# The end of a decoder block: seven of eight expert sums on the matrix engine, and the norm weight multiplied ahead of the root

## The chip, the cores and the metric

One core of a Trainium2 chip. The metric is the device time of one execution in microseconds, lower is better. The engines of the core are TensorE (PE in the rows, PEld for its weight loads), VectorE (DVE), ScalarE (ACT), GpSimd (POOL) and SyncE (SP, which here only issues transfers).

## The reference

A transformer block of 1,024 tokens (T) by 1,024 columns (D): an adaptive norm, a mixer with a state-space half and an attention half, and then an expert layer in which each token goes to two of 32 experts. The change is in the last lines alone:

```
combine = einsum('tk,tke->te', w, one_hot(flat_idx))     # two weights w per token
hid = silu(gate) * up * combine;  out = einsum('tef,efd->td', hid, w_down)
x = x + g2 * rms_norm(y, post_norm_ffn)
rms_norm(y, g) = y * rsqrt(mean(y*y) + 1e-6) * g
```

So for each token y = w0*e0 + w1*e1, the sum of its two expert rows by their weights, and the output is x2 + G2 * y * rstd(y), where x2 is the residual stream and G2 is the gate g2 multiplied with the norm weight, one row of 1,024 numbers that all tokens share.

## The kernel before

All engines have instruction lists written out by hand, with semaphores between them. The tokens are in NT = 8 tiles of 128 (one token per partition). Some 985 of the 1,030 us are the block up to and with the expert loop, which writes the two unweighted expert rows of every token to a table `y_rows` in the chip's main memory (HBM). What follows, called the ending here, turns that table into the output:

- When the last expert row is stored (`moe_stored`), SyncE issues eight loads of 1 MB, `y_g[t]` with both expert rows of tile t. The residual rows `x2_all` were loaded during the last expert steps.
- Meanwhile VectorE makes `w_diag`, pairs of diagonal matrices that hold the weights of the tiles that TensorE sums.
- The sum y of tiles 1, 2, 3, 5, 6 and 7 (`PE_TILES`) is made by TensorE: four matmuls a tile, diagonal times `y_g[t]`, into two PSUM banks. There are four pairs of banks, used in turn (`pe_sum(t)` is the pair of tile t). Tiles 0 and 4 are summed outside of it: `scaled(t)` on ScalarE multiplies e0 by its weight, and `summed(t)` on VectorE adds w1*e1.
- For each tile in order, ScalarE squares y with a running sum (`junk`, whose sum goes to `stat`), GpSimd makes the root of it in two small instructions (`inverse_root`, `rstd_done`), VectorE makes y * rstd * G2 and then, in a second pass, adds `x2_all[t]`, and SyncE issues the store of 512 KB to the output.

VectorE is the engine with the most instructions here: two passes of 1,024 columns a tile, and a third for tiles 0 and 4. The loads and the stores are all issued on SyncE's queue. `busy(bank, n)` issues n matmuls of 128 columns whose result nobody reads; the kernel has several such calls in earlier stages.

Of the kernel before, what the change touches and what calls it, by code (L numbers as in the profile page):

```python
# [10 lines left out]
ALU = mybir.AluOpType  # L11
ACT = mybir.ActivationFunctionType
AX_X = mybir.AxisListType.X

P = 128
# [11 lines left out]
def hybrid_block(nc, x, c, positions, ada_w, ada_b, pre_norm_mix, post_norm_mix, pre_norm_ffn,  # L27
                 post_norm_ffn, w_in, conv_w, conv_b, dt_bias, a_log, d_skip, ssd_norm, q_norm,
                 w_uq, kv_norm, w_ukv, mla_out_norm, w_out, w_group_router, b_group_router,
                 w_expert_router, b_expert_router, w_gate, w_up, w_down, out):  # L30

    _, T, D = x.shape
    NT = T // P
    KC = D // P
# [21 lines left out]
    HALF = 512  # L56
# [7 lines left out]
    with ctx:  # L64
        def sem(name):
            return ctx.enter_context(nc.semaphore(name))
# [4 lines left out]
        def keep(name, shape, dt=F32):  # L71
            n = int(np.prod(shape[1:])) * (2 if dt == BF16 else 4)
            t = nc.alloc_sbuf_tensor_at(name, shape, dt, offset=at[0])
            at[0] += (n + 31) // 32 * 32
            return t
# [12 lines left out]
        G2 = keep("G2", [P, D])  # L88
# [26 lines left out]
        rstd = keep("rstd", [P, 8, NT])  # L115
# [12 lines left out]
        wts = keep("wts", [P, 2, NT])  # L128
# [5 lines left out]
        def place(name, off, shape, dt=F32):  # L134
            return nc.alloc_sbuf_tensor_at(name, shape, dt, offset=REGION + off)
# [8 lines left out]
        R_S = R_U + NT * LAT * 4  # L144
# [19 lines left out]
        junk = place("junk", R_END, [P, D])  # L164
# [48 lines left out]
        y_rows = nc.dram_tensor("y_rows", [2 * T, D], F32).ap()  # L213
# [50 lines left out]
        YS_OFF = [R_A + 65536 + 4096 * i for i in range(4)] + [R_S + 4096 * i for i in range(4)]  # L264
        y_g = [place(f"y_g{i}", o, [P, 2, D]) for i, o in enumerate(YG_OFF)]
        y_sum = [place(f"y_sum{i}", o, [P, D]) for i, o in enumerate(YS_OFF)]
        PE_TILES = (1, 2, 3, 5, 6, 7)
        x2_all = place("x2_all", R_A + 88064, [P, NT, D])
        w_diag = place("w_diag", R_A + 120832, [P, 2 * len(PE_TILES), P])

        PS = ctx.enter_context(nc.psum_tensor("PS", [P, 8, HALF], F32))
        BANK = [PS[:, i, :] for i in range(8)]

        def on_pe(t):

            return sum(1 for v in PE_TILES if v < t)

        def pe_sum(t):

            n = PE_TILES.index(t) % 4 * 2  # L280
            return PS[:, n:n + 2, :].rearrange("p a n -> p (a n)")
# [14 lines left out]
        S = {n: sem(n) for n in NAMES}  # L296
# [1 line left out]
        LATE = """tx_done tx_act tx_dve gu_done silu_done hid_done th_done th_read dn_done ye_act ye_dve ye_stored0  # L298
            ye_stored1 w_ready w_here tx_half x2_stored0 x2_stored1 x2_back near_gu_act near_gu_dve near_dn_act near_dn_dve pair_step pairs_made xg_loaded0 xg_loaded1 ya_scaled ysum_done ysum_sq o_scaled o_done o_stored yg_loaded0 yg_loaded1 yg_loaded2
            yg_loaded3 yg_loaded4 yg_loaded5 yg_loaded6 yg_loaded7 moe_stored w_diag ysum_pe  # L300
            rstd_y rstd_yo rstd_x2 rank_early rev_made gate_done router_exp route_act ranks_done slots_done idx_done idx_read""".split()
        EARLY = """x_loaded0 x_loaded1 win_x_loaded0 win_rest_loaded ada_loaded0 ada_loaded1 first_loaded2 ada_row_loaded
            first_loaded0 first_loaded1 first_loaded3 first_loaded4 first_loaded5 first_loaded6 first_loaded7 first_copied first_turned
            c_ready ada_step acc_ready mod1_ready mod_rows_ready mod_summed sq_done xn_done xT_done hT_act
# [939 lines left out]
        with nc.Block() as block:  # L1244

            @block.sync
            def _(sp):
# [61 lines left out]

                sp.wait_ge(S["moe_stored"], 1)  # L1310
                for t in range(NT):
                    sp.dma_start(y_g[t][:, :, :], y_rows[2 * t * P:2 * (t + 1) * P, :].rearrange("(p j) d -> p j d", j=2))\
                        .then_inc(S[f"yg_loaded{t}"], 16)
                for t in range(NT):
                    sp.wait_ge(S["o_done"], t + 1)
                    sp.dma_start(out[0, t * P:(t + 1) * P, :], y_sum[t][:, :]).then_inc(S["o_stored"], 16)
                sp.wait_ge(S["o_stored"], 16 * NT)


            @block.gpsimd  # L1320
# [75 lines left out]
            def _(pe):  # L1396
# [258 lines left out]
                steps(pe, run)  # L1655

                pe.wait_ge(S["w_diag"], 1)
                for n, t in enumerate(PE_TILES):
                    pe.wait_ge(S[f"yg_loaded{t}"], 16)
                    if n >= 4:  # L1660
                        pe.wait_ge(S["o_scaled"], PE_TILES[n - 4] + 1)
                    for j in range(D // HALF):
                        for k in range(2):
                            last = pe.matmul(BANK[n % 4 * 2 + j], w_diag[:, 2 * n + k, :], y_g[t][:, k, j * HALF:(j + 1) * HALF],  # L1664
                                             start=(k == 0), stop=(k == 1))
                    last.then_inc(S["ysum_pe"], 1)
# [3 lines left out]
            def _(act):  # L1670
# [138 lines left out]

                steps(act, run)  # L1810

                def scaled(t):
                    act.wait_ge(S[f"yg_loaded{t}"], 16)
                    act.activation(y_sum[t][:, :], y_g[t][:, 0, :], ACT.Copy, scale=wts[:, 0, t:t + 1])\
                        .then_inc(S["ya_scaled"], 1)

                scaled(0)
                for t in range(NT):
                    if t + 1 < NT and t + 1 not in PE_TILES:
                        scaled(t + 1)  # L1820
                    if t in PE_TILES:
                        act.wait_ge(S["ysum_pe"], PE_TILES.index(t) + 1)
                    else:
                        act.wait_ge(S["ysum_done"], t + 1 - on_pe(t))
                    if t:
                        act.wait_ge(S["ysum_sq"], t)
                    act.activation(junk[:, :], pe_sum(t) if t in PE_TILES else y_sum[t][:, :], ACT.Square, scale=D ** -0.5,
                                   accum_out=stat[:, 7, t:t + 1]).then_inc(S["ysum_sq"], 1)


# [1 line left out]
            def _(dve):  # L1832
# [354 lines left out]
                                             wts[:, :, t:t + 1].to_broadcast([P, 2, P]), ALU.mult)  # L2187
                last.then_inc(S["w_diag"], 1)

                def summed(t):  # L2190
                    dve.wait_ge(S["ya_scaled"], t + 1 - on_pe(t))
                    dve.scalar_tensor_tensor(y_sum[t][:, :], y_g[t][:, 1, :], wts[:, 1, t:t + 1],
                                             y_sum[t][:, :], ALU.mult, ALU.add).then_inc(S["ysum_done"], 1)

                summed(0)
                for t in range(NT):
                    if t + 1 < NT and t + 1 not in PE_TILES:
                        summed(t + 1)
                    y = y_sum[t][:, :]
                    dve.wait_ge(S["rstd_done"], 2 * NT + t + 1)  # L2200
                    dve.scalar_tensor_tensor(y, pe_sum(t) if t in PE_TILES else y, rstd[:, 7, t:t + 1], G2[:, :], ALU.mult, ALU.mult)\  # L2201
                        .then_inc(S["o_scaled"], 1)
                    dve.wait_ge(S["o_scaled"], t + 1)
                    if t == 0:
                        dve.wait_ge(S["x2_back"], 16 * NT)
                    dve.tensor_tensor(y, y, x2_all[:, t, :], ALU.add).then_inc(S["o_done"], 1)  # L2206

# [1 line left out]
_INS = ["x", "c", "positions", "ada_w", "ada_b", "pre_norm_mix", "post_norm_mix", "pre_norm_ffn",  # L2209
# [22 lines left out]
```

## Time and profile before

| what | value |
|---|---|
| median of 3 runs | 1031.07 us (1029.06 to 1033.02) |
| the profiled execution: its time | 1031.5 us |
| the profiled execution: first to last instruction (span) | 1029.8 us |
| end of the last expert matmul | 984.4 us |
| issue of the first `y_g` load | 990.1 us |
| issue of the last output store | 1026.7 us |

Positions in the rows are microseconds from the start of the span. The profiled execution's own time is 1.7 us above its span. The two numbers in front of most rows are start and duration. Each `y_g` load appears at its issue, and its landing is a separate number. Names of buffers are shown without their numbers, so `y_sum` stands for all eight, `x_all` for `x2_all`, and `G` for `G2`.

### The profile page before, as it was taken

How to read it: one execution, taken by the hardware profiler on the slowest of the kernel's cores; microseconds unless marked ns; L12 is line 12 of the kernel's file. 1: busy time of each engine (PE TensorE's matmuls, PEld its weight loads, DVE VectorE, ACT ScalarE, POOL GpSimd, SP SyncE). 2: the span in 40 equal slices, each digit the busy share in tenths (PEclk: the TensorE clock that was granted, in tenths of full speed). 3: DMA queues.
4: the chain of work that ended last, by engine and by line, in shares of the span. 5: the costliest groups of instructions: out<-in, count | busy, mean ns of one | idle time of the engine just before them, and what ended most of it. 6: DMA issues, size and time to landing. Idle time of an engine off the chain costs nothing. (4 is left out here: it accounts for less than half of the span.)

```text
span 1029.8 us, 15197 instructions
## 1 busy us (share of the span) xinstructions
PE 969.5 (94%) x5571; PEld 581.5 (56%) x5571; DVE 522.5 (51%) x966; ACT 301.2 (29%) x584; POOL 218.2 (21%) x268
## 2 busy tenths in 40 slices
PE   7999999999999999989999999899999998999946
PEld 5544444445456656668566666596555554556512
DVE  2367356444755565556578775672333332333327
ACT  3220001223443433333223222113333332333313
POOL 2200001222500930004333322021322211222003
PEclk9999999999999999989999999999999998999968
DMA  9996422000000000013012112995999999998557
GB/s 324 360 347 227 182 81 52 0 1 3 4 1 1 1 1 1 1 41 165 21 62 82 62 62 88 415 410 195 404 415 410 406 411 397 412 415 324 195 215 285
DMA packets 54928, 192.55 MB, mean 187 GB/s; under 512 B 15354, under 2 KB 26690, under 8 KB 39362
## 3 DMA queue, kind: packets, MB, share of 16 engines
q1 hardware_dynamic: 46500, 173.10, 43.7%
q0 software_dynamic: 7056, 18.36, 4.6%
q8 instruction: 48, 0.79, 0.3%
q10 hardware_dynamic: 1296, 0.07, 0.1%
q14 instruction: 28, 0.23, 0.1%
HBM read 174.21 MB, written 24.64 MB: 193 GB/s over the span
## 5 line engine op out<-in xcount | busy, mean ns | idle before, releaser
L1608 PE MATMUL PS<-ring,xg_T 128*64 x736 | 165.4, 384 | 7.2 <-ACT near_gu L1785 6.2
L1608 PE MATMUL PS<-near_gu,xg_T 128*64 128x256 f32 x736 | 165.4, 384 | 0.0
L1608 PEld LDWEIGHTS PS<-ring,xg_T 128*64 128x64 f32 x736 | 101.8, 139 | 68.5 <-issue 22.6
L1489 PE MATMUL PS<-w_out_sb,cat_T 128*128 128x512 f32 x256 | 119.6, 609 | 3.2 <-DVE y_sc L1930 2.8
L1001 PE MATMUL PS<-hT,w_x 128*128 128x512 f32 x256 | 112.0, 594 | 0.0
L1608 PEld LDWEIGHTS PS<-near_gu,xg_T 128*64 128x64 f32 x736 | 101.8, 139 | 0.0
L424 POOL TENSOR_SCALAR rstd<-stat 128x1 f32<-128x1 f32 (+1 forms) x48 | 21.4, 447 | 378.0 <-ACT junk L604 181.3
L1634 PE MATMUL PS<-ring,hid_T 128*64 x184 | 83.8, 598 | 0.4 <-DVE hid_T L2146 0.4
L1634 PE MATMUL PS<-near_dn,hid_T 128*64 128x512 f32 x184 | 83.9, 598 | 0.0
L2137 DVE TENSOR_TENSOR hid<-PS,hid_s 128x128 f32<-128x128 f32 x46 | 11.2, 286 | 138.6 <-PE PS L1608 138.6
L1001 PEld LDWEIGHTS PS<-hT,w_x 128*128 128x128 f32 x256 | 47.8, 190 | 58.1 <-issue 57.8
L905 DVE TENSOR_REDUCE row_max<-PS 128x1 f32<-128x1024 f32 (+7 forms) x64 | 48.2, 753 | 62.6 <-PE PS L1154 62.4
L1152 PE MATMUL PS<-kT,qT 96*128 96x512 f32 (+4 forms) x192 | 76.6, 509 | 1.1 <-ACT qT L635 1.1
L1489 PEld LDWEIGHTS PS<-w_out_sb,cat_T 128*128 128x128 f32 x256 | 47.7, 195 | 50.5 <-issue 50.2
L651 ACT ACTIVATE probs<-PS,row_max 128x1024 f32<-128x1024 f32 (+7 forms) x64 | 47.4, 740 | 95.9 <-DVE row_max L905 95.5
L1221 POOL DMA_INDIRECT x_g<-h_rows,idx_i x23 | 40.8, 1775 | 157.6 <-PE PS L1585 143.2
L1050 PE MATMUL PS<-w_z,hT 128*128 128x512 f32 x128 | 56.3, 592 | 0.0
L1164 PE MATMUL PS<-ident,probs 128*128 128x128 f32 x288 | 43.4, 278 | 12.2 <-ACT probsT L659 6.5
L1785 ACT ACTIVATE near_gu<-ring 128x2048 f32 x23 | 43.8, 1906 | 22.6 <-issue 13.3
L1164 PEld LDWEIGHTS PS<-ident,probs 128*128 128x128 f32 x288 | 30.9, 141 | 29.6 <-ACT probs L651 24.1
L1634 PEld LDWEIGHTS PS<-ring,hid_T 128*64 128x64 f32 x184 | 23.3, 136 | 42.6 <-issue 41.1
L1059 PE MATMUL PS<-w_rest,hT 128*128 128x424 f32 x128 | 46.9, 519 | 0.0
(335 smaller groups left out, 1570.9 us busy)
## 6 DMA issues: line engine op xcount, KB each, us to landing
ring<-in_w_gate_dram SPq DMA_DIRECT2D x32, 1024.0 KB, 8.8
ring<-in_w_up_dram SPq DMA_DIRECT2D x32, 1024.0 KB, 11.4
ring<-in_w_down_dram SPq DMA_DIRECT2D x32, 1024.0 KB, 16.0
ada_later<-in_ada_w_dram SPq DMA_DIRECT2D x16, 1024.0 KB, 4.8
ada_first<-in_ada_w_dram SPq DMA_DIRECT2D x16, 512.0 KB, 9.4
y_g<-y_rows SPq DMA_DIRECT2D x8, 1024.0 KB, 11.8
x_in<-in_x_dram SPq DMA_DIRECT2D x8, 512.0 KB, 7.9
w_out_sb<-in_w_out_dram SPq DMA_DIRECT2D x1, 4096.0 KB, 13.8
```

The costliest lines, as they stand in the source:

```text
L651: act.activation(probs[b][:, 0:n], PS[:, 2 * b:2 * b + 2, :].rearrange("p a n -> p (a n)")[:, 0:n], ACT.Exp, bias=row_max[:, b:b + 1], acc ...
L905: dve.tensor_reduce(row_max[:, b:b + 1], PS[:, 2 * b:2 * b + 2, :].rearrange("p a n -> p (a n)")[:, 0:n], AX_X, ALU.max, negate=True).then ...
L1001: last = pe.matmul(BANK[4 + n % 4][:, :], w_x[:, k, ct * P:(ct + 1) * P], hT[:, k, hh * HALF:(hh + 1) * HALF], start=(k == 0), stop=(k == ...
L1050: last = pe.matmul(BANK[t % 2][:, 0:IN_SSD], hT[:, k, t * P:(t + 1) * P], w_z[:, k, :], start=(k == 0), stop=(k == KC - 1))
L1059: last = pe.matmul(BANK[6 + t % 2][:, 0:REST], hT[:, k, t * P:(t + 1) * P], w_rest[:, k, :], start=(k == 0), stop=(k == KC - 1))
L1152: pe.matmul(BANK[2 * b + c0 // HALF][:, 0:c1 - c0], qT[h][0:depth(h), i * P:(i + 1) * P], kT[h][0:depth(h), c0:c1], start=True, stop=c1 < ...
L1164: last = pe.transpose(BANK[4 + j // 4][:, j % 4 * P:(j % 4 + 1) * P], probs[g % 2][:, j * P:(j + 1) * P], ident[:, :])
L1221: pool.indirect_dma_start(x_g[n % 2][:, :], None, h2_rows, bass.IndirectOffsetOnAxis(ap=idx_i[:, n:n + 1], axis=0), bounds_check=T - 1, oo ...
L1489: last = pe.matmul(BANK[6 + j], cat_T[t % 2][:, k, :], w_out_sb[:, k, j * HALF:(j + 1) * HALF], start=(k == 0), stop=(k == KC - 1))
L1608: last = pe.matmul(BANK[2 + s_][rows_, 0:FF], xg_T[b][:, k, rows_], gu[u][:, s_, k, :], start=(k == 0), stop=(k == KC - 1))
L1634: last = pe.matmul(BANK[5 + j][rows_, :], hid_T[b][:, k, rows_], (near_dn[k] if u else far[:, k, :])[:, j * HALF:(j + 1) * HALF], start=(k ...
L1785: act.activation(near_gu[:, 0, :], w[:, 0 * KC * FF:1 * KC * FF], ACT.Copy).then_inc(S["near_gu_act"], 1)
```

## The change

The set `PE_TILES` becomes tiles 1 to 7. Tile 0 alone is summed by ScalarE and VectorE, and in two halves of 512 columns; its load is split in two halves as well, so that nine loads are issued. TensorE issues 46 matmuls of 128 columns whose result is not read (`busy(7, 46)`), after `w_diag` is made and ahead of its first sum. On VectorE the two passes of a tile are divided otherwise: the first, `times_gain(t)`, is y * G2, which does not need the root; the second, `with_residual(t)`, is (y*G2) * rstd + x2. They are issued with the first pass of tile t + 1 ahead of the second pass of tile t. The first pass of tiles 1 to 7 waits until ScalarE has squared the same tile (`ysum_sq`). The last tile's second pass and its store are in two halves.

```
--- before.py
+++ after.py
@@ -264,16 +264,13 @@
         YS_OFF = [R_A + 65536 + 4096 * i for i in range(4)] + [R_S + 4096 * i for i in range(4)]
         y_g = [place(f"y_g{i}", o, [P, 2, D]) for i, o in enumerate(YG_OFF)]
         y_sum = [place(f"y_sum{i}", o, [P, D]) for i, o in enumerate(YS_OFF)]
-        PE_TILES = (1, 2, 3, 5, 6, 7)
+        PE_TILES = tuple(range(1, NT))
+        y_first = place("y_first", R_S + 16384, [P, D])
         x2_all = place("x2_all", R_A + 88064, [P, NT, D])
         w_diag = place("w_diag", R_A + 120832, [P, 2 * len(PE_TILES), P])
 
         PS = ctx.enter_context(nc.psum_tensor("PS", [P, 8, HALF], F32))
         BANK = [PS[:, i, :] for i in range(8)]
-
-        def on_pe(t):
-
-            return sum(1 for v in PE_TILES if v < t)
 
         def pe_sum(t):
 
@@ -1309,12 +1306,20 @@
 
                 sp.wait_ge(S["moe_stored"], 1)
                 for t in range(NT):
-                    sp.dma_start(y_g[t][:, :, :], y_rows[2 * t * P:2 * (t + 1) * P, :].rearrange("(p j) d -> p j d", j=2))\
-                        .then_inc(S[f"yg_loaded{t}"], 16)
-                for t in range(NT):
+                    rows_t = y_rows[2 * t * P:2 * (t + 1) * P, :].rearrange("(p j) d -> p j d", j=2)
+                    if t == 0:
+                        sp.dma_start(y_g[t][:, :, 0:HALF], rows_t[:, :, 0:HALF]).then_inc(S["yg_first"], 16)
+                        sp.dma_start(y_g[t][:, :, HALF:], rows_t[:, :, HALF:]).then_inc(S["yg_loaded0"], 16)
+                    else:
+                        sp.dma_start(y_g[t][:, :, :], rows_t).then_inc(S[f"yg_loaded{t}"], 16)
+                for t in range(NT - 1):
                     sp.wait_ge(S["o_done"], t + 1)
                     sp.dma_start(out[0, t * P:(t + 1) * P, :], y_sum[t][:, :]).then_inc(S["o_stored"], 16)
-                sp.wait_ge(S["o_stored"], 16 * NT)
+                for h in range(D // HALF):
+                    sp.wait_ge(S["o_done"], NT + h)
+                    cols = slice(h * HALF, (h + 1) * HALF)
+                    sp.dma_start(out[0, (NT - 1) * P:, cols], y_sum[NT - 1][:, cols]).then_inc(S["o_stored"], 16)
+                sp.wait_ge(S["o_stored"], 16 * (NT + 1))
 
 
             @block.gpsimd
@@ -1655,6 +1660,7 @@
                 steps(pe, run)
 
                 pe.wait_ge(S["w_diag"], 1)
+                busy(7, 46)
                 for n, t in enumerate(PE_TILES):
                     pe.wait_ge(S[f"yg_loaded{t}"], 16)
                     if n >= 4:
@@ -1809,22 +1815,18 @@
 
                 steps(act, run)
 
-                def scaled(t):
-                    act.wait_ge(S[f"yg_loaded{t}"], 16)
-                    act.activation(y_sum[t][:, :], y_g[t][:, 0, :], ACT.Copy, scale=wts[:, 0, t:t + 1])\
+                for h in range(D // HALF):
+                    cols = slice(h * HALF, (h + 1) * HALF)
+                    act.wait_ge(S["yg_loaded0" if h else "yg_first"], 16)
+                    act.activation(y_sum[0][:, cols], y_g[0][:, 0, cols], ACT.Copy, scale=wts[:, 0, 0:1])\
                         .then_inc(S["ya_scaled"], 1)
-
-                scaled(0)
                 for t in range(NT):
-                    if t + 1 < NT and t + 1 not in PE_TILES:
-                        scaled(t + 1)
-                    if t in PE_TILES:
-                        act.wait_ge(S["ysum_pe"], PE_TILES.index(t) + 1)
+                    if t:
+                        act.wait_ge(S["ysum_pe"], t)
+                        act.wait_ge(S["ysum_sq"], t)
                     else:
-                        act.wait_ge(S["ysum_done"], t + 1 - on_pe(t))
-                    if t:
-                        act.wait_ge(S["ysum_sq"], t)
-                    act.activation(junk[:, :], pe_sum(t) if t in PE_TILES else y_sum[t][:, :], ACT.Square, scale=D ** -0.5,
+                        act.wait_ge(S["ysum_done"], 2)
+                    act.activation(junk[:, :], pe_sum(t) if t else y_sum[t][:, :], ACT.Square, scale=D ** -0.5,
                                    accum_out=stat[:, 7, t:t + 1]).then_inc(S["ysum_sq"], 1)
 
 
@@ -2187,23 +2189,37 @@
                                              wts[:, :, t:t + 1].to_broadcast([P, 2, P]), ALU.mult)
                 last.then_inc(S["w_diag"], 1)
 
-                def summed(t):
-                    dve.wait_ge(S["ya_scaled"], t + 1 - on_pe(t))
-                    dve.scalar_tensor_tensor(y_sum[t][:, :], y_g[t][:, 1, :], wts[:, 1, t:t + 1],
-                                             y_sum[t][:, :], ALU.mult, ALU.add).then_inc(S["ysum_done"], 1)
-
-                summed(0)
-                for t in range(NT):
-                    if t + 1 < NT and t + 1 not in PE_TILES:
-                        summed(t + 1)
-                    y = y_sum[t][:, :]
+                for h in range(D // HALF):
+                    cols = slice(h * HALF, (h + 1) * HALF)
+                    dve.wait_ge(S["ya_scaled"], h + 1)
+                    dve.scalar_tensor_tensor(y_sum[0][:, cols], y_g[0][:, 1, cols], wts[:, 1, 0:1],
+                                             y_sum[0][:, cols], ALU.mult, ALU.add).then_inc(S["ysum_done"], 1)
+
+                def times_gain(t):
+
+                    if t:
+                        dve.wait_ge(S["ysum_sq"], t + 1)
+                        dve.tensor_tensor(y_sum[t][:, :], pe_sum(t), G2[:, :], ALU.mult).then_inc(S["o_scaled"], 1)
+                    else:
+                        dve.wait_ge(S["ysum_done"], 2)
+                        dve.tensor_tensor(y_first[:, :], y_sum[0][:, :], G2[:, :], ALU.mult).then_inc(S["o_scaled"], 1)
+
+                def with_residual(t, c0, c1):
+
+                    dve.wait_ge(S["o_scaled"], t + 1)
                     dve.wait_ge(S["rstd_done"], 2 * NT + t + 1)
-                    dve.scalar_tensor_tensor(y, pe_sum(t) if t in PE_TILES else y, rstd[:, 7, t:t + 1], G2[:, :], ALU.mult, ALU.mult)\
-                        .then_inc(S["o_scaled"], 1)
-                    dve.wait_ge(S["o_scaled"], t + 1)
-                    if t == 0:
-                        dve.wait_ge(S["x2_back"], 16 * NT)
-                    dve.tensor_tensor(y, y, x2_all[:, t, :], ALU.add).then_inc(S["o_done"], 1)
+                    dve.scalar_tensor_tensor(y_sum[t][:, c0:c1], (y_sum[t] if t else y_first)[:, c0:c1], rstd[:, 7, t:t + 1],
+                                             x2_all[:, t, c0:c1], ALU.mult, ALU.add).then_inc(S["o_done"], 1)
+
+                dve.wait_ge(S["x2_back"], 16 * NT)
+                times_gain(0)
+                with_residual(0, 0, D)
+                times_gain(1)
+                for t in range(2, NT):
+                    times_gain(t)
+                    with_residual(t - 1, 0, D)
+                for h in range(D // HALF):
+                    with_residual(NT - 1, h * HALF, (h + 1) * HALF)
 
 # ---- launch: one core; inputs and output as the reference has them ----
 _INS = ["x", "c", "positions", "ada_w", "ada_b", "pre_norm_mix", "post_norm_mix", "pre_norm_ffn",
```

On VectorE, from the six or seven `w_diag` instructions to the end of the program. Numbers behind names tell the tile (`y_sum3_286` is `y_sum[3]`), and `PS` is the sum that TensorE left in PSUM. Before, tiles 0 to 4:

```order
L2186 TENSOR_TENSOR w_diag_292<-ident_49,wts_93 128x256 x6
L2192 SCALAR_TENSOR_TENSOR y_sum0_283<-y_g0_275,wts_93,y_sum0_283 128x1024
L2201 SCALAR_TENSOR_TENSOR y_sum0_283<-y_sum0_283,rstd_84,G2_59 128x1024
L2206 TENSOR_TENSOR y_sum0_283<-y_sum0_283,x2_all_291 128x1024
L2201 SCALAR_TENSOR_TENSOR y_sum1_284<-PS,rstd_84,G2_59 128x1024
L2206 TENSOR_TENSOR y_sum1_284<-y_sum1_284,x2_all_291 128x1024
L2201 SCALAR_TENSOR_TENSOR y_sum2_285<-PS,rstd_84,G2_59 128x1024
L2206 TENSOR_TENSOR y_sum2_285<-y_sum2_285,x2_all_291 128x1024
L2192 SCALAR_TENSOR_TENSOR y_sum4_287<-y_g4_279,wts_93,y_sum4_287 128x1024
L2201 SCALAR_TENSOR_TENSOR y_sum3_286<-PS,rstd_84,G2_59 128x1024
L2206 TENSOR_TENSOR y_sum3_286<-y_sum3_286,x2_all_291 128x1024
L2201 SCALAR_TENSOR_TENSOR y_sum4_287<-y_sum4_287,rstd_84,G2_59 128x1024
```

After, the same place, tiles 0 to 4:

```order
L2188 TENSOR_TENSOR w_diag_293<-ident_49,wts_93 128x256 x7
L2195 SCALAR_TENSOR_TENSOR y_sum0_283<-y_g0_275,wts_93,y_sum0_283 128x512 x2
L2205 TENSOR_TENSOR y_first_291<-y_sum0_283,G2_59 128x1024
L2211 SCALAR_TENSOR_TENSOR y_sum0_283<-y_first_291,rstd_84,x2_all_292 128x1024
L2202 TENSOR_TENSOR y_sum1_284<-PS,G2_59 128x1024
L2202 TENSOR_TENSOR y_sum2_285<-PS,G2_59 128x1024
L2211 SCALAR_TENSOR_TENSOR y_sum1_284<-y_sum1_284,rstd_84,x2_all_292 128x1024
L2202 TENSOR_TENSOR y_sum3_286<-PS,G2_59 128x1024
L2211 SCALAR_TENSOR_TENSOR y_sum2_285<-y_sum2_285,rstd_84,x2_all_292 128x1024
L2202 TENSOR_TENSOR y_sum4_287<-PS,G2_59 128x1024
L2211 SCALAR_TENSOR_TENSOR y_sum3_286<-y_sum3_286,rstd_84,x2_all_292 128x1024
L2202 TENSOR_TENSOR y_sum5_288<-PS,G2_59 128x1024
```

The third pass of tile 4 (L2192 in the midst of tile 3's) is gone, and a first pass (L2202) now stands between the two passes of the tile ahead of it.

On TensorE, from the end of the expert loop (the branch) to its last sum. Before:

```order
L1230 UNCONDITIONAL_BRANCH
L1664 MATMUL PS<-y_g1_276,w_diag_292 128x512 x4
L1664 MATMUL PS<-y_g2_277,w_diag_292 128x512 x4
L1664 MATMUL PS<-y_g3_278,w_diag_292 128x512 x4
L1664 MATMUL PS<-y_g5_280,w_diag_292 128x512 x4
L1664 MATMUL PS<-y_g6_281,w_diag_292 128x512 x4
L1664 MATMUL PS<-y_g7_282,w_diag_292 128x512 x4
```

After:

```order
L1227 UNCONDITIONAL_BRANCH
L1412 MATMUL PS<-ones_50,ident_49 128x128 x46
L1670 MATMUL PS<-y_g1_276,w_diag_293 128x512 x4
L1670 MATMUL PS<-y_g2_277,w_diag_293 128x512 x4
L1670 MATMUL PS<-y_g3_278,w_diag_293 128x512 x4
L1670 MATMUL PS<-y_g4_279,w_diag_293 128x512 x4
L1670 MATMUL PS<-y_g5_280,w_diag_293 128x512 x4
L1670 MATMUL PS<-y_g6_281,w_diag_293 128x512 x4
L1670 MATMUL PS<-y_g7_282,w_diag_293 128x512 x4
```

The 46 unread matmuls stand behind the branch, and tile 4 (`y_g4_279`) is summed between tiles 3 and 5.

On SyncE's queue the loads stay in their order, one more of them, and the stores in theirs, one more as well, as the diff shows.

## Rows read from the trace of the kernel before

**Rows 1.** The page of the profile.

```profile
span 1029.8 us, 15197 instructions
```

**Rows 2.** The chain that ended last, in order of time: start, us, what.

```profile
990.44 6.94 DMA y_g<-y_rows
997.52 13.61 PE PS L1664 x24
...
1014.33 1.30 DVE y_sum L2201
...
1025.47 1.23 DVE y_sum L2206
```

**Rows 3.** Timeline of TensorE: unread matmuls of an earlier stage, first and last sums.

```profile
689.77 6.86 PE L1407 MATMUL PS<-ones,ident 128*128 128x128 f32 x60
...
997.52 6.73 PE L1664 MATMUL PS<-y_g,w_diag 128*128 128x512 f32 x8 [13.13 <-DMA y_g<-y_rows]
...
1018.68 2.74 PE L1664 MATMUL PS<-y_g,w_diag 128*128 128x512 f32 x6
```

**Rows 4.** Half-microsecond windows: length, PE busy (count), clock, DMA share, GB/s.

```profile
986.50:987.00 0.50, 0.00 (x0) 0.61 0.00 0
...
1003.50:1004.00 0.50, 0.50 (x2) 0.82 1.14 475
```

**Rows 5.** Windows: length, busy of PE, PEld, DVE, ACT, POOL; clock, DMA share, GB/s.

```profile
8.00:12.00 4.00, 3.39 (x29) 2.90 (x28) 2.53 (x4) 3.26 (x6) 2.28 (x5) 1.00 1.07 363
...
997.50:1001.00 3.50, 3.48 (x4) 1.50 (x5) 1.39 (x2) 1.06 (x2) 0.80 (x2) 0.50 1.00 424
...
1016.00:1020.00 4.00, 4.00 (x11) 1.74 (x10) 3.97 (x4) 1.11 (x2) 3.07 (x4) 1.00 0.35 138
```

**Rows 6.** First and last load: KB, us to landing; the last one's issue.

```profile
y_g<-y_rows SPq DMA_DIRECT2D x1, 1024.0 KB, 4.8
...
y_g<-y_rows SPq DMA_DIRECT2D x1, 1024.0 KB, 19.4
...
993.63 0.48 SPq L1312 DMA_DIRECT2D y_g<-y_rows  x1
```

**Rows 7.** The first, second and last store: KB, us to landing.

```profile
out_dram<-y_sum SPq DMA_DIRECT2D x1, 512.0 KB, 12.1
out_dram<-y_sum SPq DMA_DIRECT2D x1, 512.0 KB, 6.5
...
out_dram<-y_sum SPq DMA_DIRECT2D x1, 512.0 KB, 2.6
```

**Rows 8.** Timeline of SyncE's queue: the issues of those three stores.

```profile
1002.14 0.34 SPq L1316 DMA_DIRECT2D out_dram<-y_sum  x1
...
1008.97 0.34 SPq L1316 DMA_DIRECT2D out_dram<-y_sum  x1
...
1026.72 0.33 SPq L1316 DMA_DIRECT2D out_dram<-y_sum  x1
```

**Rows 9.** Timeline of VectorE, ScalarE and GpSimd: start, us, engine, line, [idle before].

```profile
988.11 2.10 DVE L2186 TENSOR_TENSOR w_diag<-ident,wts 128x256 f32<-128x256 f32 x6 [2.98 <-issue]
...
1011.15 1.02 ACT L1827 ACTIVATE junk<-PS 128x1024 f32<-128x1024 f32 x1 [1.28 <-PE PS L1664]
...
1012.29 1.28 DVE L2192 SCALAR_TENSOR_TENSOR y_sum<-y_g,wts,y_sum 128x1024 f32<-128x1024 f32 x1
1012.35 1.29 POOL L424 TENSOR_SCALAR rstd<-stat 128x1 f32<-128x1 f32 x1 [2.56 <-ACT junk L1827]
...
1014.83 0.22 POOL L424 TENSOR_SCALAR rstd<-stat 128x1 f32<-128x1 f32 x1 [0.54 <-ACT junk L1827]
1015.14 0.57 POOL L426 TENSOR_TENSOR rstd<-rstd,minus_half 128x1 f32<-128x1 f32 x1
```

**Rows 10.** Groups of VectorE by shape: count, busy us, mean ns of one.

```profile
L1923 DVE TENSOR_TENSOR cat_T<-PS,cat_gain 128x512 f32<-128x512 f32 x8 | 5.5, 687 | 6.4 <-PE PS L1476 6.4
...
L2206 DVE TENSOR_TENSOR y_sum<-y_sum,x_all 128x1024 f32<-128x1024 f32 x8 | 9.8, 1225 | 0.3
```

More of the change, by code:

```diff
@@ L300, in hybrid_block @@
             yg_loaded3 yg_loaded4 yg_loaded5 yg_loaded6 yg_loaded7 moe_stored w_diag ysum_pe
-            rstd_y rstd_yo rstd_x2 rank_early rev_made gate_done router_exp route_act ranks_done slots_done idx_done idx_read""".split()
+            rstd_y rstd_yo rstd_x2 rank_early rev_made gate_done yg_first router_exp route_act ranks_done slots_done idx_done idx_read""".split()
         EARLY = """x_loaded0 x_loaded1 win_x_loaded0 win_rest_loaded ada_loaded0 ada_loaded1 first_loaded2 ada_row_loaded
```

## The prediction

> **What bounds the kernel now.** I read the chain that ended last first, since the change touches only the last 40 us of a span of 1029.8 us [rows 1]. The reader is to see in it which kind of work stands nearest the end: after the first load of the ending (990.44, the second of the eight issues) comes a long stretch of TensorE sums (997.52 for 13.61 us), then one root, and then nothing but VectorE passes of 1.2 to 1.3 us from 1014.33 to 1025.47 + 1.23 = 1026.70 [rows 2]. Those are five tiles of two passes in 12.37 us, 2.47 a tile: VectorE is the bound of the last 12 us, 3.97 of 4.00 us busy in the window 1016 to 1020, in which the transfers are only 0.35 busy [rows 5]. It is late because its work came late. In the window 997.5 to 1001 TensorE has a granted clock of 0.50, which is 1.2 GHz, after having been idle since the expert loop [rows 5], and its first eight sums take 6.73 us against 2.74 for six at full clock, which is 0.43 us from one to the next [rows 3]. The clock reaches 2.4 GHz only within the half microsecond to 1004, 6.2 us after the first sum [rows 4].
>
> Then I read the transfers. The first load is issued at 990.1, one issue ahead of the 990.44 above, and takes 4.8 us, so it lands at 994.9. The last lands at 993.63 + 19.4 = 1013.0 [rows 6]. That is seven loads in 18.1 us, 2.6 us for each MB, at 424 GB/s and all 16 engines busy [rows 5]. The first store is issued at 1002.14 and lands 12.1 us later, at 1014.2; the second is issued at 1008.97 and lands 6.5 later, at 1015.5; the last, with nothing ahead of it, needs 2.6 us [rows 7, 8]. So stores wait behind the loads that were issued ahead of them, and then come out one in 1.24 us. From the last store's landing (1026.72 + 2.6 = 1029.3) to the end of the span it is 0.5 us.
>
> **The change part by part.**
>
> Diagonals: seven where six took 2.10 us from 988.11, 0.35 each [rows 9], so `w_diag` is ready at 990.6 and not 990.2. The first 1 MB lands at 994.9, and that hides it.
>
> Unread matmuls: in an earlier stage 60 took 6.86 us at full clock, (6.86 - 0.27) / 59 = 0.11 us apart [rows 3], so 0.22 at half clock. The 46 begin at 990.6 at half clock, since TensorE stands at 1.2 GHz from about 986.7 on, 2.3 us after its last work [rows 4]. If the clock rises as late as it did before, 6.2 us after the first matmul, 28 run slowly until 996.8 and 18 at full clock until 998.8. Bounds: 46 x 0.11 = 5.1 us (done at 995.7, hidden) and 46 x 0.22 = 10.1 us (1000.7). I take 998.8. The load of tile 1 landed at about 997.4, so tile 1's sum is held by 1.4 us; but at full clock a tile needs 4 x 0.43 = 1.7 us while loads come every 2.6, so TensorE has caught up by tile 2 or 3. The clock should stay up, as the gaps between tiles (0.9 us) are shorter than the 2.3 us after which it fell.
>
> Tile 4 on TensorE: four matmuls more, 1.7 us, inside the 2.6 us of its load. It takes 1.28 us from VectorE [rows 9] and a multiplication of a similar length from ScalarE. Neither sets the end any more once the loads do.
>
> Tile 0 in halves: its sum is ready sooner by about a microsecond, and its store perhaps two microseconds sooner than 1002.1. That store stands behind the loads anyhow, so I count nothing. The two half loads have pieces of 2 KB instead of 8 KB. Bounds: nothing, and the rate of an early window of loads in pieces of 1 to 2 KB, 363 GB/s against 424 [rows 5]: 1 MB costs 2.9 instead of 2.5 us, so 0.4. I take 0.2, as all later loads stand behind it.
>
> The two passes: the first becomes a product of PSUM and G2. A product of 512 columns out of PSUM takes 0.69 us and one of 1,024 in SBUF 1.23 [rows 10], so it is about 1.23 where the old one took 1.28; the second goes from 1.23 to 1.28. The pair stays at 2.47 us, just under the loads' 2.6. What changes is the order: the root leaves the path. Before, a tile went square, root, pass, pass; now the first pass runs beside the root. The root costs 0.9 us (0.22 and 0.57 with a gap) [rows 9].
>
> Last tile, from its landing at 1013.0: start of its sums 0.14 us later (as 997.38 to 997.52 before [rows 2]), four matmuls 3 x 0.43 + 0.59 = 1.9, done at 1015.1; square until GpSimd starts 1.2 (1011.15 to 1012.35 [rows 9]), 1016.3; first pass 1.2, 1017.5; the second pass of tile 6, issued ahead of tile 7's, 1.3, 1018.8; two halves of about 0.71 (half of 1.28 and half of the 0.15 us that does not shrink, by rows 10's two lengths), 1020.2. A half store alone needs 2.6 - 0.62 = 2.0, then 0.5: the span would end at 1022.7. VectorE's own load allows that: first pass of tile 1 at 998.8 + 1.9 + 1.2 = 1001.9, seven tiles of 2.47 are 17.3, so 1019.4 with the start of the first, at the earliest.
>
> The store queue: four stores will have been issued before the last load lands, against three before, and they come out from 1014.2 on at 1.24 us. Eight stores' worth: 1014.2 + 7 x 1.24 = 1022.9, + 0.5 = 1023.4. This is later than 1022.7, so **the transfers set the end**, not VectorE: the stores of tiles 4 to 7 are issued at about 1013.1, 1015.7, 1018.8 and 1019.5/1020.2, each before its turn in the queue. With the 0.2 of the half loads: 1023.6, which is 6.2 us less than 1029.8. The profiled execution took 1031.5 us, so 1025.3; the median of the runs lies 0.4 lower, so 1024.9. I predict 1025.0.
>
> One rule speaks against the new second pass. In the trace GpSimd's first root instruction took 1.29 us, not 0.22, when it began under a VectorE pass with both inputs in SBUF (1012.29 to 1013.57), and 0.22 under a pass that reads PSUM (1014.33) [rows 2, 9]. The Trainium skill, "SBUF — State Buffer", Who interferes with whom, says that a VectorE instruction with two SBUF inputs contends with a GpSimd instruction that reads SBUF, and that the one that comes second blocks; the trace agrees. The new second pass has two SBUF inputs. But each root starts at the same moment as the first pass of its own tile, which reads PSUM: by the row it costs nothing. If it were held all the same, tile 7's root would wait until tile 6's second pass is over at 1018.8, and the halves would be 0.9 later; that gives 1023.6, the queue's own time.
>
> **Rivals.**
>
> A. Stores go ahead of loads. Stores now come sooner; if three of them took their 1.24 us before the last load, it would land at 1016.7, and the last tile's 9.7 us behind it end at 1026.4: 3.4 us gained, 1027.7. Against it is the first store's 12.1 us [rows 7].
>
> B. VectorE remains the bound, because the wait for the square leaves holes that its 0.13 us of slack a tile cannot fill, or a product out of PSUM is slower than 1.23. Each 0.1 us a tile costs 0.7; a hole of one square (1.2 us) and 0.25 a tile (1.8) on top of the 1019.4 at which VectorE could be done, and 2.5 for the half store and the end, give 1024.9: 4.9 gained, 1026.2.
>
> C, on the other side: the clock stays at 1.2 GHz through the ending. Then the 46 unread matmuls run until 1000.7 and 28 sums at 0.85 us until 1024.7; square, first pass, the second pass of tile 6, two halves, store and end add 1.2 + 1.2 + 1.3 + 1.4 + 2.0 + 0.5: 1032.3, 2.5 slower, 1033.6. TensorE's work from 990.6 is 46 x 0.11 + 28 x 0.43 = 17.2 us at full clock. To lose, its end must pass 1022.1, so the clock would have to stay low until about 1019 (half of the time at half clock is lost); if it rises as late as before, at 1003.7, nothing is lost. Against it: it rose after 6.2 us of the same kind of work.
>
> D. More than forecast: the queue drains faster than 1.24, and the last tile's chain sets the end, or the last load lands sooner: 7.2 to 8.5 gained, 1023 to 1024.
>
> **How the numbers follow.** Forecast 0.67, A 0.09, B 0.12, C 0.05, D 0.07. The forecast's own range is 1023.8 to 1026.3. The range is 1022.5 to 1028.0; it takes in A, B and D and leaves out C and the spread of three runs beyond it. About 0.5%, 5.2 us, is what a measurement of this kernel can tell from no change. The forecast lies only 1.0 us beyond that, so a sixth of its chance falls within: faster by more than 0.5% 0.65, within it 0.31, slower 0.04.
>
> **What would show it.** In the changed kernel: 46 unread matmuls from about 990.6, and clock 1.00 before the sum of tile 1; TensorE idle between tiles from tile 3 on; tile 7's load landing at 1013 to 1013.5; roots of 0.22 + 0.57 us at every tile; stores 1.24 us apart from 1014 to 1023 with the transfers busy to the end; VectorE done at about 1020. The prediction is wrong if VectorE is still without a gap after 1010, if the last load lands after 1015, or if the clock is 0.50 after 1004.

## The result and the profile after

The changed kernel is slower: 1034.86 us (median of 14 runs, 1032.46 to 1041.33) against 1029.03 us for the kernel before (median of 14 runs, 1026.98 to 1033.02), a ratio of 1.0056 with a 95% interval of 1.0040 to 1.0071. The forecast was 1025.0, 6 us below the 1031.07 of the three runs that it started from.

The chain of the changed kernel that ended last, in order of time (start, us, what), has the first answer:

```profile
985.83 2.45 DVE w_diag L2188 x7
...
988.32 12.13 PE PS L1412 x92
1000.44 24.05 PE PS L1670 x56
...
1024.52 1.02 ACT junk L1829
...
1028.74 0.66 DVE y_sum L2211
```

TensorE is on it from 988.32 to 1024.49 without a gap. And the counts are not those of the program: 46 unread matmuls appear as x92, and the 28 matmuls of seven tiles as x56. These are the groups of the same line in the kernel before and in the changed one (duration of an execution, min/median/max ns; first and last start; executions overlap, so that they start closer together than they are long):

```profile
L1664 PE MATMUL PS<-y_g,w_diag x48: 592/593/1190, 997.5 to 1020.8; 128*128 128x512 f32 x48
```

```profile
L1670 PE MATMUL PS<-y_g,w_diag x56: 592/592/595, 1000.3 to 1023.9; 128*128 128x512 f32 x56
```

Six tiles are 24 matmuls in the program and 48 executions in the trace of before. Each f32 matmul is carried out as two, which start 0.43 us apart at full clock. A tile therefore costs TensorE 8 x 0.43 = 3.43 us, not the 1.7 of the prediction, and that is more than the 2.6 us of its load.

The windows that answer to [rows 4, 5] (length, busy by engine, clock, DMA share, GB/s):

```profile
991.00:991.50 0.50, 0.50 (x5) 0.50 0.61 143
991.50:992.00 0.50, 0.50 (x5) 0.83 0.88 303
...
1016.00:1020.00 4.00, 4.00 (x10) 1.71 (x9) 2.98 (x4) 1.11 (x2) 1.08 (x3) 1.00 0.45 181
```

The unread matmuls did lift the clock: it reaches 2.4 GHz (1.00) within the half microsecond to 992, 3.4 us after the first of them, and all sums run at full clock. In the window 1016 to 1020, where VectorE had been busy 3.97 us, it is busy 2.98 and TensorE 4.00. What VectorE waits for in each tile (timeline):

```profile
1018.80 1.22 DVE L2202 TENSOR_TENSOR y_sum<-PS,G 128x1024 f32<-128x1024 f32 x1 [1.02 <-ACT junk L1829]
1018.85 0.22 POOL L421 TENSOR_SCALAR rstd<-stat 128x1 f32<-128x1 f32 x1 [2.56 <-ACT junk L1829]
...
1019.94 1.27 DVE L2211 SCALAR_TENSOR_TENSOR y_sum<-y_sum,rstd,x_all 128x1024 f32<-128x1024 f32 x1
```

The passes and the root cost what was forecast, 1.22, 1.27 and 0.22 us, and VectorE is idle for 1.02 us ahead of the first pass of each tile from 3 on. The loads that answer to [rows 6] (both halves of tile 0, tile 1, the last; KB and us to landing) are not as forecast:

```profile
y_g<-y_rows SPq DMA_DIRECT2D x1, 512.0 KB, 4.3
y_g<-y_rows SPq DMA_DIRECT2D x1, 512.0 KB, 6.4
y_g<-y_rows SPq DMA_DIRECT2D x1, 1024.0 KB, 8.4
989.78 0.60 SPq L1314 DMA_DIRECT2D y_g<-y_rows  x1
...
y_g<-y_rows SPq DMA_DIRECT2D x1, 1024.0 KB, 19.0
```

The first half takes 4.3 us, hardly less than the 4.8 of the whole. Tile 1 lands at 998.2, 9.7 us after the first issue at 988.5, where it had been 7.3. The stores, the forecast's bound (the first, the second, and the median of the seven whole ones):

```profile
out_dram<-y_sum SPq DMA_DIRECT2D x1, 512.0 KB, 13.2
out_dram<-y_sum SPq DMA_DIRECT2D x1, 512.0 KB, 4.8
...
out_dram<-y_sum SPq DMA_DIRECT2D x7, 512.0 KB, 2.6
```

The first two still stand behind the loads. From the third on, issued at 1014.37, every store lands within 2.7 us of its issue, and the whole ones are issued 3.4 us apart, as the sums are. None after the second takes longer than a store with nothing ahead of it [rows 7].

The expert loop ends at a position that differs by up to 6 us between executions (979.2 to 985.2 in the fourteen traces here), of kernels that are alike up to there. The stage that the change touches is therefore compared from the loop's end to the end of the span, which I call the ending. Each row has one profiled execution of its kernel. The columns are positions in us after the loop's end; ratio and interval are to the kernel before, from the timed runs.

| kernel | first sum | last sum ends | ending | ratio (95% interval) |
|---|---|---|---|---|
| before | 13.1 | 37.0 | 45.4 | |
| the change | 17.8 | 41.8 | 49.9 | 1.0056 (1.0040, 1.0071) |
| change, no unread matmuls | 15.5 | 42.2 | 50.2 | 1.0045 (1.0029, 1.0061) |
| change, 33 unread | 16.1 | 40.1 | 48.1 | 1.0044 (1.0026, 1.0062) |
| change, tile 4 back | 17.4 | 38.0 | 46.0 | 1.0017 (0.9999, 1.0035) |
| change, whole load | 17.6 | 41.7 | 49.7 | 1.0058 (1.0042, 1.0073) |
| before + tile 4 | 13.1 | 40.0 | 47.7 | 1.0028 (1.0008, 1.0048) |
| before + 24 unread | 13.1 | 33.9 | 42.3 | 0.9977 (0.9966, 0.9988) |
| before + 46 unread | 17.5 | 38.1 | 46.5 | 1.0014 (0.9994, 1.0034) |
| before + half loads | 15.9 | 38.5 | 46.8 | 1.0026 (1.0010, 1.0042) |
| before + new order | 13.1 | 36.7 | 44.7 | 0.9993 (0.9979, 1.0007) |
| new order + 24 unread | 13.8 | 34.4 | 42.5 | 0.9965 (0.9949, 0.9981) |
| five tiles, not the last | 13.1 | 31.2 | 41.7 | 0.9972 (0.9953, 0.9991) |
| five tiles, with the last | 13.2 | 32.6 | 41.2 | 0.9958 (0.9942, 0.9974) |

The 4.5 us from 45.4 to 49.9 are these: the first sum starts 4.7 later, the sums take 24.0 instead of 23.9 (eight executions more, none at half clock), and what follows the last of them is 8.0 instead of 8.4. The medians of the timed runs are 5.8 us apart; what the other 1.3 is, the two traces do not show.

### The profile page after: what moved, and what is told of

It reads as the page before. It is cut to its first block and busy times, and to the rows that moved or that the text cites. A ratio compares the mean times of both kernels' runs of the same rounds, so it can differ in the third digit from the quotient of the medians.

```text
span 1032.5 us, 15411 instructions
## 1 busy us (share of the span) xinstructions
PE 980.3 (95%) x5671; PEld 593.9 (58%) x5671; DVE 521.9 (51%) x968; ACT 300.7 (29%) x584; POOL 215.7 (21%) x268
## 5 line engine op out<-in xcount | busy, mean ns | idle before, releaser
L1412 PE MATMUL PS<-ones,ident 128*128 128x128 f32 x366 | 44.8, 282 | 5.7 <-DVE w_diag L2188 5.7
L1639 PEld LDWEIGHTS PS<-ring,hid_T 128*64 128x64 f32 x184 | 23.3, 136 | 42.6 <-issue 41.1
```

The lines of the kernel that those rows point to most:

```text
L1412: pe.matmul(BANK[bank][:, 0:P], ident[:, :], ones[:, :], start=True, stop=True)
L1639: last = pe.matmul(BANK[5 + j][rows_, :], hid_T[b][:, k, rows_], (near_dn[k] if u else far[:, k, :])[:, j * HALF:(j + 1) * HALF], start=(k ...
```

## Experiments

**The change without its unread matmuls.**

```
-                busy(7, 46)
```

> The change without its 46 unread matmuls. Times are counted from the end of the expert loop's last matmul to the end of the span (before 45.4 us, the change 49.9). Theory P, that TensorE's sums set the end because each of their matmuls is carried out as two (8 of 0.43 us a tile, 3.43 us): TensorE starts at the landing of tile 1, some 2.2 us sooner, but at half clock, which costs 1.8 to 3.1 us over the 56 matmuls; 49.4 to 50.8 us, no more than 1 us from the change either way. Theory Q, that VectorE's new wait for the square sets the end: the squares follow the sums, so nothing moves by more than that either. A large gain (over 3 us) would mean that the unread matmuls alone are the loss.

50.2 us: TensorE starts with the landing, 2.3 us sooner, and loses 2.7 at half clock. That 46 unread matmuls cost about as much as they give is as P says; but both theories forecast that little would move, so this run tells little between P and Q.

**The change with 33 of them.**

```
-                busy(7, 46)
+                busy(7, 33)
```

> The change with 33 unread matmuls instead of 46. P: they end (66 executions, 3.5 us at half clock, then 0.114 us each) about 9.2 us after their start and not 12.1, just ahead of tile 1's landing; TensorE starts 2.1 us sooner at full clock and the end comes 2.1 us sooner, 47.8 us. Q, that the wait for the square and not TensorE's pace sets the end: less than 0.5 us gained, as the first pass keeps waiting. R, that the half loads of tile 0 are the loss: nothing gained, as TensorE's start is then set by the landing of tile 1 alone.

48.1 us, 1.8 less. The rows (chain):

```profile
989.16 10.27 PE PS L1412 x66
999.43 24.05 PE PS L1670 x56
```

The end moves with TensorE's start, so Q falls. The 66 took 1 us longer than expected, because the clock rose 5.5 us after their start here. The timed ratio, 1.0044 against 1.0056, does not separate the two kernels.

**The kernel before with 24 unread matmuls, and then with 46.**

```
                 pe.wait_ge(S["w_diag"], 1)
+                busy(7, 24)
```

> The kernel before with one thing added: 24 unread matmuls ahead of the first sum, which end just ahead of tile 1's landing. P: TensorE starts at the same time as before but at 2.4 GHz; 48 executions take 20.6 us instead of 23.9, and the end comes 2.7 to 3.3 us sooner than before, 42.1 to 42.7 us from the loop's end. Q or R: VectorE stays the bound and the order of its passes is the old one, so less than 1 us gained.

> The kernel before with 46 unread matmuls and nothing else. P: 92 executions end 17.5 to 18.5 us after the loop, then 48 at full clock, 20.6, end at 38.1 to 39.1; square, root, two passes, store 7.8: 46 to 47 us, 0.5 to 1.5 slower than before, where 24 of them made it 3.1 faster. Q, that the order of VectorE's passes is the loss: the same as with 24, 42.3 us.

42.3 and 46.5 us. Timeline of the first, chain of the second:

```profile
988.38 7.30 PE L1407 MATMUL PS<-ones,ident 128*128 128x128 f32 x48 [5.60 <-DVE w_diag L2187]
...
995.86 20.87 PE L1665 MATMUL PS<-y_g,w_diag 128*128 128x512 f32 x48 [0.18 <-DMA y_g<-y_rows]
```

```profile
984.78 12.07 PE PS L1407 x92
996.85 10.32 PE PS L1665 x24
```

With 24 the unread matmuls end 0.2 us before tile 1 lands, and nearly all that the clock gives is kept: 3.1 us. With 46 the first sum starts 4.4 us after that load has landed, and the gain turns into 1.1 us of loss. In the timed runs 24 are faster than none, 0.9977 (2.2 us in the medians), and slower with 46 than with 24, as the two intervals do not meet; 46 (1.0014) cannot be told from none. The 3.1 us is at the high end: the clock of the kernel before rose later in its trace (6.2 us after the first sum) than in the four others whose TensorE starts with the sums (3.4 to 5.5).

**The kernel before with tile 4 on TensorE; the change with tile 4 taken off it.**

```
-        PE_TILES = (1, 2, 3, 5, 6, 7)
+        PE_TILES = (1, 2, 3, 4, 5, 6, 7)
```

> The kernel before with tile 4 summed on TensorE and nothing else. P: 8 executions more, 3.43 us at the end of TensorE's chain; behind the last sum come square, root, both passes and a store, 1.2 + 0.9 + 2.5 + 3.1 us; 2.5 to 3.0 us slower than before, some 48 us. Q: VectorE loses a pass of 1.28 us and is the bound, so 1.3 us faster than before.

```
-        PE_TILES = tuple(range(1, NT))
+        PE_TILES = (1, 2, 3, 5, 6, 7)
...
+                    if t == 3:
+                        dve.wait_ge(S["ya_scaled"], N_FIRST + 1)
+                        dve.scalar_tensor_tensor(y_sum[4][:, :], y_g[4][:, 1, :], wts[:, 1, 4:5],
+                                                 y_sum[4][:, :], ALU.mult, ALU.add).then_inc(S["ysum_done"], 1)
```

ScalarE's part of tile 4's sum comes back in the same way.

> The change with tile 4 summed on ScalarE and VectorE again, and all else as in the change (46 unread matmuls, half loads of tile 0, the new order of the passes). Counted from the end of the expert loop (before 45.4 us, the change 49.8). P, that TensorE's executions set the end: 8 fewer at 0.43 us, so 3.4 us less, 46.4 us. Q, that VectorE's wait for the square sets it: VectorE gets a pass of 1.28 us back, so about 51 us.

47.7 us (+2.3) and 46.0 us (-3.9). The chain of the first shows a TensorE that is never idle and VectorE waiting for its last sum:

```profile
996.50 26.87 PE PS L1664 x56
...
1023.39 1.02 ACT junk L1827
...
1026.82 1.22 DVE y_sum L2206
```

Both signs are P's; Q said -1.3 and +1. The timed runs have them too: 1.0028 (1.0008 to 1.0048) for tile 4 alone, and 1.0017 instead of 1.0056 without it. This is the largest part of the loss. What follows the last sum is 7.7 us here, in the old order, and 8.0 in the new one.

**The change with tile 0 loaded whole; the kernel before with it loaded in halves.**

```
-                        sp.dma_start(y_g[t][:, :, 0:HALF], rows_t[:, :, 0:HALF]).then_inc(S["yg_first"], 16)
-                        sp.dma_start(y_g[t][:, :, HALF:], rows_t[:, :, HALF:]).then_inc(S["yg_loaded0"], 16)
+                        sp.dma_start(y_g[t][:, :, :], rows_t).then_inc(S["yg_loaded0"], 16)
```

> The change with the load of tile 0 whole again; the two halves are still worked on apart, both after it. Counted from the end of the expert loop (the change 49.8 us). P, that the end follows TensorE's 92 + 56 executions, which wait for no load: the loads land some 2 us sooner after their first issue, and the end stays, 49.8 us. R, that the half loads are a part of the loss: 47.5 to 48 us.

> The kernel before with tile 0 loaded in two halves of 512 columns (ScalarE waits for both) and nothing else. In the change tile 1 landed 9.7 us after the first issue and not 7.3. P: here TensorE waits for tile 1, so its chain starts 2.3 us later; 45.4 + 2.3 less the 0.6 for which the last root waits on VectorE, 47 to 47.7 us. If the halves cost the transfers nothing, 45.4.

49.7 us, no change, and 46.8 us, 1.4 slower. In the second, the timeline of the two engines that wait for loads:

```profile
992.40 1.15 ACT L1815 ACTIVATE y_sum<-y_g,wts 128x1024 f32<-128x1024 f32 x1 [12.54 <-DMA y_g<-y_rows]
...
995.17 22.54 PE L1665 MATMUL PS<-y_g,w_diag 128*128 128x512 f32 x48 [15.95 <-DMA y_g<-y_rows]
```

TensorE starts 15.9 us after the loop instead of 13.1. Tile 1 lands 9.0 to 10.0 us after the first issue in the five traces with half loads, and 7.2 to 7.4 in the nine with a whole one: 1.6 to 2.8 us later. The last load tells less: 24.5 to 25.3 us with halves, 22.8 to 23.3 in seven traces with a whole load but 25.1 and 25.2 in the other two. In the change the delay of tile 1 is covered by the unread matmuls, and so costs nothing there.

**The kernel before with the new order of the passes; with 24 unread matmuls as well.** Tiles 0 and 4 off TensorE, tile 0's load whole, otherwise the VectorE code of the change.

> The kernel before with the new order of the passes and the last tile in halves, and nothing else of the change: tiles 0 and 4 on ScalarE and VectorE, tile 0's load whole, no unread matmuls. P: TensorE works as before and ends 37.0 us after the loop; square, first pass, second pass of tile 6, two halves, half a store and the end are 8.0 us; 45.0 us, 0.4 faster than before. Q, that the new wait for the square costs VectorE time: 47 to 48 us.

> The same with 24 unread matmuls ahead of the first sum. P: TensorE's 48 executions all at 2.4 GHz from 13.1 us after the loop, ended at 33.7, and 8.0 us more: 41.7 us, 0.6 less than the 42.3 of the kernel before with the 24 alone, whose last root was waited for. Q: no faster than that one, 42.3 us or more.

44.7 and 42.5 us. The order alone gives 0.7 us in the trace, 0.3 of it because the clock rose sooner there (5.5 us after the first sum); the timed runs cannot tell it from nothing. In the second the 48 executions took 8.50 us, as the clock rose only 6.1 us after their start, and it is no better than the kernel before with the same 24 (42.3).

**Five tiles on TensorE**, 24 unread matmuls, new order, whole load.

```
-        PE_TILES = tuple(range(1, NT))
+        PE_TILES = (1, 2, 4, 5, 6)
```

> The same once more, with five tiles (1, 2, 4, 5, 6) on TensorE and tiles 0, 3 and 7 on ScalarE and VectorE. P carried on: TensorE ends at 13.1 + 5 x 3.43 = 30.3 us, and then VectorE or the stores set the end: gain of tile 6 at 31.5, two first passes, a second pass, two halves and a half store give 39.1; the stores, one in 1.24 us from 29.8 on, give 39.0. 39 to 40 us, 5.5 to 6.5 faster than before. Against it: if VectorE, with a third pass for three tiles, is the bound again (23.6 us of passes from about 12 on, with waits), 41 us or more.

41.7 us: the number of the second theory, but not its reason. TensorE ended at 31.2 and not 30.3, in part because it waited 0.35 us for tile 4's load. And VectorE is idle for 0.53 us before its last half passes, and what it waits for is GpSimd.

```profile
1013.63 1.28 DVE L2227 SCALAR_TENSOR_TENSOR y_sum<-y_sum,rstd,x_all 128x1024 f32<-128x1024 f32 x1
1013.85 2.27 POOL L425 TENSOR_SCALAR rstd<-stat 128x1 f32<-128x1 f32 x1 [0.53 <-ACT junk L1837]
1014.82 1.22 DVE L2215 TENSOR_TENSOR y_first<-y_sum,G 128x1024 f32<-128x1024 f32 x1
1015.96 1.28 DVE L2227 SCALAR_TENSOR_TENSOR y_sum<-y_sum,rstd,x_all 128x1024 f32<-128x1024 f32 x1
1016.21 1.46 POOL L427 TENSOR_TENSOR rstd<-rstd,minus_half 128x1 f32<-128x1 f32 x1
```

The root of tile 7 takes 2.27 + 1.46 us where 0.22 + 0.57 is usual. The first of its instructions ends only when two VectorE passes with both inputs in SBUF are over (1014.91 and 1016.04), the second only after the third (1017.24).

```
-        PE_TILES = (1, 2, 4, 5, 6)
+        PE_TILES = (1, 2, 4, 5, 7)
```

> Five tiles on TensorE, but 1, 2, 4, 5 and 7, so that tile 6 and not the last is summed on VectorE; 24 unread matmuls, new order, whole load. With tile 7 on VectorE the last root stood behind VectorE's passes with two SBUF inputs and took 3.8 us instead of 0.9, and the ending 41.7 us. If that was the loss: tile 7 lands at 28.6 us after the loop, TensorE ends at 32.1 and 8.0 us more give 40.1 us. If VectorE's third pass for three tiles was it: 41.5 us again or more.

41.2 us. Tile 7's first pass reads PSUM again, and its root takes 0.22 + 0.57; but tile 6's root stands behind the same kind of passes, TensorE ends at 32.6 and not 32.1 after waiting for the last load, and VectorE comes to tile 7's first pass 0.6 us late. These two make up the 1.1 us by which 40.1 was missed. The exchange gained 0.6 us in the trace, where 1.6 had been expected if the held root was the loss; the timed runs do not separate the two kernels. This one has the lowest ratio of the study, 0.9958 (0.9942 to 0.9974), though its interval meets those of the three other kernels that are faster than the one before; against the change it is 8.7 us shorter in the ending.

## Why the prediction was wrong

**The step that failed is the price of a matmul.** The prediction took "4 x 0.43 = 1.7 us" for a tile and 0.11 us for an unread matmul. 0.43 and 0.11 are right for one execution, but the program's f32 matmul is two. Rows on record said so: in the kernel before, four matmuls for each of six tiles are 24, and the chain had 24 executions in its first 13.61 us alone [rows 2], with TensorE at work until 1021.4 [rows 3]. At 1.7 us a tile its last sum would have ended some 1.9 us after the last load had landed at 1013.0, and the windows have it busy for all of 1016 to 1020 [rows 5]. The Trainium skill, "Perfetto Trace Analysis", Engine Utilization, halves the array's output rate for FP32_LOW_HIGH; if that is what runs here, I estimate from the page's figure 0.43 us for 512 columns. The trace agrees for one execution, and it has two of them, 0.86 us, for a matmul of the program.

Everything that was built on it fell with it. "TensorE has caught up by tile 2 or 3" became a TensorE that never catches up: 3.43 us a tile against loads every 2.6. Tile 4's sum, counted as hidden, is 3.4 us on the path (taken back from the change: 3.9, of which 0.4 is an earlier start with one diagonal fewer; added to the kernel before: 2.3, since there VectorE had kept what follows the last sum waiting for 0.6, and the clock rose a microsecond sooner after the first sum, which is worth 0.5). The unread matmuls, counted as 8.2 us and done 14.4 us after the loop's end, took 12.1 and were done after 17.8. The first sum started 17.8 us after the loop, where the landing of tile 1 allowed 15.5, and 13.1 with the load whole.

Of the signs that the prediction named, three did not come: "TensorE idle between tiles from tile 3 on" (it was never idle), stores 1.24 us apart up to 1023, and VectorE done at about 1020. But none of the three that were to show it wrong came either: VectorE had gaps, the last load landed at 1013.2, and the clock was at 1.00 long before 1004.

**The clock.** That it would rise and stay up was right. When it rises after TensorE's start differs between executions: 3.4 us in the change and 5.5 with 33 unread matmuls, though both issue the same up to there; 3.5 in the kernel before with 24 and 6.1 in the new order with 24; 3.2 to 6.2 over all fourteen traces. The 6.2 that the prediction used [rows 4] was the latest of them.

**VectorE and the stores.** Its passes were costed right, and the roots were not held in the change, as the prediction argued from [rows 9]. But with a sum every 3.43 us neither VectorE (2.47) nor the stores, each landed within 2.7 us of its issue from the third on, could be the bound. So "the transfers set the end" was wrong. Taking the root off the path gave nothing in the change: with tile 7's first pass beside the root, tile 6's second pass stands ahead of tile 7's instead, and the last sum is followed by 8.0 us, as against 7.7 in the old order when TensorE is the bound.

**The half loads.** "I take 0.2" was mis-sized: for tile 1 it was 1.6 to 2.8 us, some ten times as much. The windows show 143 and 303 GB/s between 991 and 992 in the change, 2.5 to 3.5 us after the first issue. At the same distance from its first issue the kernel before, with whole loads, has 442:

```profile
992.50:993.00 0.50, 0.00 (x0) 0.50 1.05 442
993.00:993.50 0.50, 0.00 (x0) 0.50 1.06 442
```

Whether the 2 KB pieces or the one more issue does it was not tried.

**The rivals.** None named the right mechanism. C ended on the right side, but for a clock that stays low, and TensorE's work in it was counted at half as well. With two executions a matmul, and the clock rising after the 3.4 us of this trace, the prediction's own method gives 15 x 0.22 + 77 x 0.114 = 12.1 us of unread matmuls and 56 x 0.43 = 24.1 of sums, the two lengths that came.

## What to carry to other kernels

Multiply a duration by the count that the trace has for that line, and check it against how long the engine is busy, before pricing one instruction of the program; where the two do not agree with the program, one instruction may be several executions. Unread matmuls that keep the clock up pay only as far as they end ahead of the data: here 24 gave 3.1 us in the traces (2.2 in the medians), and 46 took 1.1. Moving work off the engine that ends last is worth nothing if the engine that feeds it has no slack; here six tiles on TensorE beat seven by 4 us in the timed runs, and five beat six in the traces alone (41.2 and 41.7 against 42.3 and 42.5 us), which the timed runs do not separate.

## What the runs showed of the hardware

- An f32 matmul is carried out as two executions of equal length in all 14 traces, one starting 0.43 us after the other for 512 columns and 0.11 us for 128, at 2.4 GHz.
- A GpSimd instruction on 128 numbers took 2.27 us instead of 0.22 when it began under a VectorE pass with both inputs in SBUF and another such pass followed: it ended 0.08 us after the second (1016.12 and 1016.04). In the kernel before one ended 0.08 us after the first pass, 1016.96 and 1016.88, although another had begun:

```profile
1015.65 1.23 DVE L2206 TENSOR_TENSOR y_sum<-y_sum,x_all 128x1024 f32<-128x1024 f32 x1
1016.04 0.92 POOL L424 TENSOR_SCALAR rstd<-stat 128x1 f32<-128x1 f32 x1 [0.33 <-ACT junk L1827]
...
1016.79 1.28 DVE L2201 SCALAR_TENSOR_TENSOR y_sum<-y_sum,rstd,G 128x1024 f32<-128x1024 f32 x1
```

  The Trainium skill, "SBUF — State Buffer", Summary: rules for kernel authors, has the one that comes second blocked until the first finishes. The row of 0.92 us agrees; in the row of 2.27 us the block lasted for a second pass too. What decides between the two is open.
- A 1 MB load split in two by columns made the load behind it land 1.6 to 2.8 us later, and its first half landed 4.2 to 4.5 us after its issue, where the whole took 4.7 to 4.8.
